# Weight blocks split in halves, and a new order of additions, dilated heads and last squares, in a two-layer decoder step

## What was changed

- Weight blocks are loaded, copied and subtracted in two halves of 1024 columns. A half has its own load, counted by its own semaphore; TensorE waits for a half before its first product. Where products go through a block by output columns (`grp`, `mo`, `f*d2`), a load waits for the whole old block and a product for both halves.
- The scaled group outputs `zF` get eight places in `xs_flat` in place of two in `tmp`, and one wait of ScalarE goes.
- In the memory output projection (`mo`) and ahead of it, and around the first dilated query block (`dq`), splits are moved behind additions, tile copies or attention steps.
- The masking of dilated heads is a function of its own; the last heads and samples come in another order on VectorE, which also copies the last turned keys.
- TensorE sums the last squares: first the GpSimd sum of seven, then the eighth directly, ahead of the second group of output transposes.

```diff
@@ block.sync
             def load_block(n):
-                if n >= NSPLIT:
-                    eng.wait_ge(half_used, 2 * (n - NSPLIT + 1))
...
-                eng.dma_start(raw_as(n % NSPLIT, src.shape[1]), src).then_inc(raw_in[n % NSPLIT], 16)
+                nk = src.shape[1]
+                for half in range(2):
+                    if n >= NSPLIT:
+                        eng.wait_ge(half_used, 2 * (n - NSPLIT) + (2 if by_columns(n - NSPLIT) else 1 + half))
+                    ks = slice(half * nk // 2, (half + 1) * nk // 2)
+                    eng.dma_start(raw_as(n % NSPLIT, nk)[:, ks, :], src[:, ks, :]).then_inc(raw_in[n % NSPLIT][half], 16)
@@ block.scalar
-                landed(eng, n, more)
-                nc.scalar.activation(whi[:, n % NSPLIT, :], raw[:, n % NSPLIT, :], ACT.Copy).then_inc(hi_ready, 1)
+                for half in range(2):
+                    landed(eng, n, half, more)
+                    nc.scalar.activation(half_block(whi, n, half), half_block(raw, n, half), ACT.Copy).then_inc(hi_ready, 1)
...
             def high_items(gen, l):
+                upto(N0[f"mo{l}"] + 3)
                 for i in range(4):
-                    upto(N0[f"mo{l}"] + min(i + 3, 5))
                     for j in range(2):
                         high_tiles(gen, 4 * i + 2 * j, G0[f"mo{l}"] + 2 * i + j)
+                    if i:
+                        upto(N0[f"mo{l}"] + min(i + 3, 5))
...
-                    eng.wait_ge(h_ready, 8 + (2 * gi - 1 + j if gi else 0))
                     eng.wait_ge(acc_free, g)
...
-                        last = nc.scalar.activation(zF[:, j, m, :], acc[:, 2 * (g % 2) + m, 0:T], ACT.Copy, scale=gains[:, c:c + 1])
+                        last = nc.scalar.activation(zF[:, 2 * gi + j, m, :], acc[:, 2 * (g % 2) + m, 0:T], ACT.Copy, scale=gains[:, c:c + 1])
@@ block.tensor
                 for i in range(nb):
-                    block_ready(n + i, nmore)
                     for k in range(8):
+                        if k % 4 == 0:
+                            block_ready(n + i, k // 4, nmore)
...
+            def final_statistics(of, first):
+                for c in range(3):
+                    tn = P if c < 2 else TS
                     for m in range(2):
+                        last = mm(ab[0:tn, 3, 300 + c:301 + c], of[:, m, c * P:c * P + tn], ones[:, 0:1],
+                                  start=first and c == m == 0, stop=not first and m == 1, skip_group_check=True)
+                return last
...
+                if k == 1:
+                    eng.wait_ge(sq_added, 7 * SQ0["final"] + 6)
+                    final_statistics(ssq, True)
+                    eng.wait_ge(sq_ready, 8 * SQ0["final"] + 8)
+                    final_statistics(sq, False).then_inc(stat_ready, 1)
                 eng.wait_ge(y_ready, 4 * j + 4)
-                if k == 3:
-                    statistics(STAT["final"], 0, 3)
@@ block.vector
-                eng.wait_ge(hi_ready, more + (n + 1))
-                v.tensor_tensor(wlo[:, n % NSPLIT, :], raw[:, n % NSPLIT, :], whi[:, n % NSPLIT, :].bitcast(F32),
-                                ALU.subtract).then_inc(lo_ready, 1)
+                for half in range(2):
+                    eng.wait_ge(hi_ready, more * 2 + (2 * n + half + 1))
+                    v.tensor_tensor(half_block(wlo, n, half), half_block(raw, n, half), half_block(whi, n, half).bitcast(F32),
+                                    ALU.subtract).then_inc(lo_ready, 1)
...
                 for i in range(4):
-                    upto(N0[f"mo{l}"] + i + 2)
                     for j in range(2):
                         block_used(N0[f"mo{l}"] + i, half=1 + j)
                         add_x(G0[f"mo{l}"] + 2 * i + j, 4 * i + 2 * j)
                         if i + j:
                             low_tiles(f"ffn{l}", 4 * i + 2 * j - 2)
+                        if i == 0 and j == 0:
+                            upto(N0[f"mo{l}"] + 3)
+                        if i == 2 and j == 0:
+                            upto(N0[f"mo{l}"] + 4)
...
+            dil_masked(6)
             dil_max(6)
+            dil_masked(7)
+            dil_probabilities(6)
             dil_max(7)
-            dil_probabilities(6)
             dil_turned()
+            dil_finish(6)
             dil_probabilities(7)
-            dil_finish(6)
             dil_turned()
-            dil_finish(7)
             v.memset(PTzD, 0.0)
             eng.drain()
             dil_samples_max(0)
+            dil_finish(7)
             dil_samples_probabilities(0)
             dil_samples_turned(0)
+            dil_last_key_copied()
             dil_samples_max(1)
             dil_samples_probabilities(1)
             eng.wait_ge(vrep_in, 16 * TS)
             dil_samples_rows(0)
+            dil_samples_turned(1)
             following(eng, t_ready)
             samples_out(acc[:, 0, 0:P], NH, 0)
-            dil_samples_turned(1)
@@ block.gpsimd
-                for j in range(1, 8):
+                for j in range(1, 7 if gen == "final" else 8):
```

More of the change, by code:

```diff
@@ L203, in trunk @@
         stage_u = kv_flat[:, 0:1024]
-        zF = tmp[:, 0:4 * T].rearrange("p (j m t) -> p j m t", j=2, m=2)
+        zF = xs_flat[:, 0:16 * T].rearrange("p (j m t) -> p j m t", j=8, m=2)
         gain_rows = att[:, 2048:2304]
@@ L212, in trunk @@
         Pn = tmp[:, 1152:1536]
-        PT = tmp[:, 1536:1920]
+        PT = tmp[:, 1552:1936]
         Pm = tmp[:, 0:1024].rearrange("p (a q j) -> p a q j", a=2, q=2)
@@ L233, in trunk @@
         ident_in, gains_in, mask_in = sem("ident_in"), sem("gains_in"), sem("mask_in")
-        raw_in = [sem(f"raw_in{i}") for i in range(NSPLIT)]
+        raw_in = [[sem(f"raw_in{i}_{half}") for half in range(2)] for i in range(NSPLIT)]
         hi_ready, lo_ready = sem("hi_ready"), sem("lo_ready")
@@ L252, in trunk @@
         scored = sem("scored")
+        own_keys = sem("own_keys")
         kt_ready, kt_free = sem("kt_ready"), sem("kt_free")
@@ L370, in cached_landed, with landed, half_block, by_columns @@
             eng.wait_ge(cached_in[CACHED_SLOT[key]], CACHED_LAND[key])
-        def landed(eng, n, more=0):
-            eng.wait_ge(raw_in[n % NSPLIT], more * 4 + 16 * (n // NSPLIT + 1))
+        def landed(eng, n, half, more=0):
+            eng.wait_ge(raw_in[n % NSPLIT][half], more * 4 + 16 * (n // NSPLIT + 1))
+        def half_block(buf, n, half):
+            return buf[:, n % NSPLIT, half * BLK // 2:(half + 1) * BLK // 2]
+        def by_columns(n):
+            name = [p for p, nb, _ in PHASES if nb and N0[p] <= n][-1]
+            return name in ("grp", "mo0", "mo1", "f0d2", "f1d2")
         xg = xs_flat[:, 0:DC * T].rearrange("p (m t) -> p m t", m=DC)
@@ L396, in load_block @@
                 src = weight_source(n)
-                eng.dma_start(raw_as(n % NSPLIT, src.shape[1]), src).then_inc(raw_in[n % NSPLIT], 16)
+                nk = src.shape[1]
[4 more added lines that the diff above has]
+                    eng.dma_start(raw_as(n % NSPLIT, nk)[:, ks, :], src[:, ks, :]).then_inc(raw_in[n % NSPLIT][half], 16)
             def loop_blocks(name, turns, per, source):
-                with eng.Fori(0, turns) as i:
+                peeled = 1 if by_columns(N0[name] - 1) else 0
+                for j in range(per * peeled):
+                    load_block(N0[name] + j)
+                with eng.Fori(peeled, turns) as i:
                     for j in range(per):
                         n = N0[name] + j
-                        eng.wait_ge(half_used, 2 * per * i + 2 * (n - NSPLIT + 1))
                         src = source(i, j)
-                        eng.dma_start(raw_as(n % NSPLIT, src.shape[1]), src).then_inc(raw_in[n % NSPLIT], 16)
+                        for half in range(2):
+                            eng.wait_ge(half_used, 2 * per * i + 2 * (n - NSPLIT) + 1 + half)
+                            ks = slice(4 * half, 4 * half + 4)
+                            eng.dma_start(raw_as(n % NSPLIT, 8)[:, ks, :], src[:, ks, :]).then_inc(raw_in[n % NSPLIT][half], 16)
             def cols(w, k0, nk, c):
@@ L561, in mem_attention @@
                 samples_exp(0)
-                upto(mo + 3)
                 samples_exp(1)
@@ L672, in _ @@
             side_copy(SIDE["kt"], stage)
+            upto(N0["dq"])
             side_copy(SIDE["kt"] + 1, stage2[0:TS, 0:MEMD])
-            upto(N0["dq"] + 1)
             for m in range(0, DC, 2):
@@ L678, in _ @@
                 high_tiles("mix1", m)
+                if m == 2:
+                    upto(N0["dq"] + 1)
             def dil_exp(h):
@@ L696, in dil_keys @@
                     eng.wait_ge(s_ready, NH_MEM + (NH - 2 if b == 0 else NH))
-                for part in range(2):
+                for part in range(1 if b == TS - 1 else 2):
                     g = gk + 2 * b + part
                     eng.wait_ge(turned, TURN0["dk"] + 2 * b + part + 1)
-                    if part:
+                    if part == (b < TS - 1):
```

(51 more changed lines are left out.)

## The program it belongs to

```python
def trunk(x, mem_k, mem_v, pool_buf, win_k, win_v):
    for l in range(DEPTH):                                   # DEPTH = 2
        if l == N_A_LAYERS:                                  # shared keys and values, once
            hkv = _rmsnorm(x, norm_kv)
            k_new = (hkv @ w_k_shared).reshape(n, t, N_KV_HEADS, HEAD_DIM)
            v_new = (hkv @ w_v_shared).reshape(n, t, N_KV_HEADS, HEAD_DIM)
        h = _rmsnorm(x, norm_mix[l])
        if l < N_A_LAYERS:
            u = h @ pool_w_in[l]
            u_ext = u if pool_buf is None else jnp.concatenate([pool_buf[l], u], axis=1)
            x = x + _pool_mix(u_ext, t, pool_w_group[l], pool_scale[l]) @ pool_w_out[l]
        else:
            x = x + _dilated_mix(h, dil_w_q[j], dil_w_o[j], attend)
        x = x + _mem_attend(_rmsnorm(x, norm_mem_q[l]), mem_k[l], mem_v[l], mem_w_q[l], mem_w_o[l])
        h = _rmsnorm(x, norm_ffn[l])
        x = x + (silu(h @ ffn_w_gate[l]) * (h @ ffn_w_up[l])) @ ffn_w_down[l]
    return _rmsnorm(x, norm_final)
```

## Baseline

| | before |
|---|---|
| median of 3 runs (range) | 2376.31 us (2375.81 to 2376.61) |
| the profiled execution | 2376.49 us, span 2374.6 us |
| TensorE (PE) busy | 2319.3 us (98%) |
| VectorE (DVE) busy | 1308.8 us (55%) |
| ScalarE (ACT) busy | 911.1 us (38%) |
| GpSimd (POOL) busy | 114.4 us (5%) |
| mean granted TensorE clock | 0.994 |
| PE busy in 0 to 60 us (start) | 46.0 us |
| PE busy in 330 to 400 us (memory attention, layer 0) | 65.1 us |
| PE busy in 1000 to 1200 us (feed-forward) | 200.0 us |
| PE busy in 1400 to 1460 us (last dilated heads, samples) | 52.6 us |
| PE busy in 1460 to 1520 us (dilated output projection) | 55.0 us |
| PE busy in 1520 to 1560 us (memory attention, layer 1) | 35.8 us |
| PE busy in 2340 us to the end | 26.8 us |

### Profiler output for the unedited kernel

One profiled execution on the slowest core, in us unless ns is written; L12 is line 12 of the kernel. 1 busy time (PEld: TensorE's weight loads), 2 busy tenths in 40 slices (PEclk: granted clock), 3 DMA queues, 4 the chain that ended last, 5 costly groups with the idle time before them and its releaser, 6 DMA issues.

```text
span 2374.6 us, 44090 instructions
## 1 busy us (share of the span) xinstructions
PE 2319.3 (98%) x19160; PEld 2283.6 (96%) x19160; DVE 1308.8 (55%) x1310; ACT 911.1 (38%) x777; POOL 114.4 (5%) x131
## 2 busy tenths in 40 slices
PE   7999999999999999999999999989999999999998
PEld 6899998999999999999999998889999999999998
DVE  7578555655445554455546764565554455544554
ACT  6433444433333333333444334543333333333333
POOL 0000111100000000000101021120000000000001
PEclk9999999999999999999999999999999999999999
DMA  7565664555555555555556456545555555555553
GB/s 240 195 195 170 222 201 172 165 181 183 179 177 177 177 178 182 185 179 177 178 187 209 152 199 232 178 155 183 177 177 177 180 183 181 180 178 177 177 180 123
DMA packets 376208, 433.22 MB, mean 182 GB/s; under 512 B 7936, under 2 KB 344144, under 8 KB 375582
## 3 DMA queue, kind: packets, MB, share of 16 engines
q1 hardware_dynamic: 365838, 397.50, 51.2%
q0 software_dynamic: 9552, 33.68, 4.0%
q10 hardware_dynamic: 720, 0.58, 0.1%
HBM read 426.21 MB, written 6.45 MB: 182 GB/s over the span
## 4 chain that ended last, share of the span: by engine, by line
PE 88%; issue 4%; DVE 3%; DMA 2%; ACT 2%; POOLq 1%; DVEq 0%; POOL 0%; SPq 0%; ACTq 0%
PE acc L757 28%; PE acc L759 28%; PE acc L758 28%; DVE wlo L1233 1%; POOLq L1835 1%; ACT whi L456 1%; DMA raw<-in_pool_w_out 1%; PE ab L1004 0%; PE acc L835 0%; PE acc L856 0%; DMA raw<-in_dil_w_q 0%; PE acc L836 0%; PE acc L837 0%; DMA raw<-in_mem_w_v 0%; DMA raw<-in_mem_w_k 0%
## 5 line engine op out<-in xcount | busy, mean ns | idle before, releaser
L1233 DVE TENSOR_TENSOR wlo<-raw,whi 128x2048 fp32r<-128x2048 f32 x372 | 851.5, 2291 | 592.4 <-ACT whi L456 571.2
L757 PE MATMUL acc<-xs,whi 128*128 128x264 f32 (+1 forms) x3776 | 1081.6, 286 | 6.8 <-DVE x L1288 3.1
L759 PE MATMUL acc<-xs,wlo 128*128 128x264 f32 (+1 forms) x3776 | 1073.4, 284 | 0.0
L758 PE MATMUL acc<-xs,whi 128*128 128x264 f32 (+1 forms) x3776 | 1072.7, 284 | 0.0
L456 ACT ACTIVATE whi<-raw 128x2048 fp32r<-128x2048 f32 x372 | 710.3, 1912 | 897.6 <-DMA raw<-in_ffn_w_up 327.8
L757 PEld LDWEIGHTS acc<-xs,whi 128*128 128x128 f32 x3776 | 709.9, 188 | 8.3 <-DVE x L1288 3.8
L759 PEld LDWEIGHTS acc<-xs,wlo 128*128 128x128 f32 x3776 | 713.6, 189 | 0.0
L758 PEld LDWEIGHTS acc<-xs,whi 128*128 128x128 f32 x3776 | 711.2, 188 | 0.3
L757 PE MATMUL acc<-hA,whi 128*128 128x264 f32 (+1 forms) x1216 | 347.0, 285 | 6.0 <-ACT tmp L656 2.1
L759 PE MATMUL acc<-hA,wlo 128*128 128x264 f32 (+1 forms) x1216 | 345.7, 284 | 0.0
L758 PE MATMUL acc<-hA,whi 128*128 128x264 f32 (+1 forms) x1216 | 344.9, 284 | 0.0
(11 more groups left out here) (289 smaller groups left out, 1152.1 us busy)
## 6 DMA issues: line engine op xcount, KB each, us to landing
raw<-in_ffn_w_gate SPq DMA_DIRECT2D x88, 1024.0 KB, 5.0
raw<-in_ffn_w_up SPq DMA_DIRECT2D x88, 1024.0 KB, 5.0
raw<-in_ffn_w_down SPq DMA_DIRECT2D x88, 1024.0 KB, 5.3
raw<-in_dil_w_q SPq DMA_DIRECT2D x24, 1024.0 KB, 5.0
raw<-in_pool_w_in SPq DMA_DIRECT2D x16, 1024.0 KB, 5.3
raw<-in_pool_w_out SPq DMA_DIRECT2D x16, 1024.0 KB, 5.4
raw<-in_mem_w_v SPq DMA_DIRECT2D x8, 1024.0 KB, 7.8
raw<-in_mem_w_k SPq DMA_DIRECT2D x8, 1024.0 KB, 5.1
```

The lines of the kernel that those rows point to most:

```text
L757: mm(out, w_hi, hi_, start=first, stop=False)
L758: mm(out, w_hi, lo_, start=False, stop=False)
L759: return mm(out, w_lo, hi_, start=False, stop=last)
L1233: v.tensor_tensor(wlo[:, n % NSPLIT, :], raw[:, n % NSPLIT, :], whi[:, n % NSPLIT, :].bitcast(F32), ALU.subtract).then_inc(lo_ready, 1)
```

## Forecast, written ahead of the run

The prediction took TensorE to bound the kernel, busy 2319.3 of 2374.6 us. Its terms summed to some 14 us, taken as 13 for a little lost to next waits, giving 2363.5 us, range 2357 to 2369.

## On the chip

The edit saved 0.91% of the run time.

The changed kernel takes 2354.04 us (median of 4 runs, 2353.1 to 2354.8) against 2376.06 us before (4 runs), a ratio of 0.9909 with a 95% interval from 0.9891 to 0.9926. The predicted 2363.5 us and its range of 2357 to 2369 us lie above it. The profiled execution has a span of 2352.3 us (2374.6 before).

What follows compares the result with a forecast made beforehand.

Steps and rivals of the forecast that it cites:

- the tiles of the memory output projections: Memory output projections, with the first tiles of the dilated queries: about 2.5 us won together.
- The price of waits: Whole kernel: everything the change can move lies in the 55 us in which TensorE is idle, spread over the transitions.
- The sign of the dilated heads: Reordered dilated heads and samples: of some 5.5 us of waits, the largest 1.9 us, 2.5 us are won back.
- The output projection of the dilated attention: Dilated output projection: half a copy runs beside half a subtraction, taking nearly 0.9 us off a period; 3.5 us won.
- The scaled group outputs: Scaled group outputs: with their own place they no longer wait for the pooled splits; about 2 of 2.1 us won.
- The start: First projection: halves take about 2 us off its 4.1 us wait behind a whole copy and a whole subtraction.
- The end: End of the kernel: statistics no longer stand behind the GpSimd addition and two groups of transposes; 1.5 us won.
- The cost that would have made it slower: Loops: two further waits per block, 372 blocks, each hold TensorE's queue about 0.02 us; costs 15 us; chance of slower 0.03.

Runs made afterwards that it cites:

- the first three experiments: Kernel before with only memory-attention order moved: 2365.56 us; kernel before with only halves: 2366.06 us; changed kernel with old dilated heads and samples order: 2349.33 us.

## Looking back

### Why the prediction was wrong

It forecast a faster kernel, and rightly, but 13 us where 22 were measured. The main cause of the measured gain is that weight splits no longer stand in the way, and it has two parts of nearly equal size. With only the splits around the memory attention moved behind it, and whole blocks, the kernel took 2365.56 us, 11.2 us less than before; with only the half-size loads, copies and subtractions, and every order as before, it took 2366.06 us, 10.7 us less. That the two add up to nearly the whole 22.0 us is partly chance: beside them the change has the new places of the scaled group outputs, worth 2 to 4 us in the traces, and a new order of the last dilated heads, which took 4.7 us away.

**The step that failed most: the memory attention had no term in the sum at all.** Only the tiles of the memory output projections had one, 2.5 us together with the first dilated queries. The memory attention gave 9.0 us in the traces (1.6 of them just ahead of any moved split, where the clock fell behind a wait of 2.5 us before and did not fall behind one of 1.2 us after), the memory output projections 4.8, and the stretch with the first dilated queries 2.5. The list of waits showed 3.2 and 2.9 us for the turned probabilities in the two layers; the prediction passed them over. In VectorE's fixed order two subtractions of 2.29 us stood inside the chain of the attention, for blocks that TensorE needed only afterwards. TensorE waited for the probabilities behind the first of them, and behind that wait its granted clock was 0.50: in layer 0, 64 small products took 3.20 us in place of 1.87. With only the order of the splits changed, the wait was 1.0 us, the clock stayed at 1.00, and the attention and output projection of the two layers were together 12.3 us shorter, again with the 1.6 us of clock in them. With only the halves, the wait was still 3.0 us.

The Trainium skill, in "TensorE: Matmul & The Clock Gate", Part 1: The HAM clock gate, says that the engine's clock has two states, half and full rate, and that idling brings it to the lower one. The trace agrees: 1.00 before the wait, 0.50 behind it. That it need not come to this behind a shorter wait shows where the program is the same: behind 2.54 us for turned memory keys the clock was 0.50 in the execution before and 1.00 in the one with the order alone changed.

In the memory output projection, additions into `x` and GpSimd's sums of squares stood behind splits: TensorE waited 1.1 and 0.8 us for them in each layer, and with the order changed neither wait is left.

**The price of waits was read from idle time only.** The prediction said that all that can be won lies in the 55 us in which TensorE is idle. Of the 22.3 us by which the span fell, 17.1 were idle time and 5.2 were busy time, products that had run at the lower clock after a wait.

**The sign of the dilated heads was wrong.** The new order of heads and samples was taken as 2.5 us won; the stretch became 6.4 us longer (44.9 us; 39.2 in the changed kernel with the old order). The prediction counted the waits that the order might remove and did not follow the engines that it holds. VectorE takes the maximum of the last head after the probabilities of the one before; this turns the earlier head's probabilities about 1.5 us sooner. But ScalarE has the exponentials of the last head ahead of its next copy of keys, and TensorE waited 3.5 us for that copy, at half the clock afterwards. With this one exchange undone the kernel took 2349.37 us, with the whole old order of heads and samples 2349.33 us: both some 4.7 us less than the change as made. So without that exchange the change wins 27 us, and the rest of the new order wins nothing that these times show.

**The output projection of the dilated attention was right in mechanism and a little too small:** 3.5 us were expected, 4.7 measured in the traces, 4.2 with the halves alone. The half of a copy (0.96 us) stands where 1.81 us stood, and the waits for additions, 2.5 us in this stretch before, are gone. But of the nearly 0.9 us that a period was to lose it lost 0.50 (7.05 to 6.55 us), since the two half subtractions take 2.65 us where the whole one took 2.29; the last section shows what they collide with.

**The scaled group outputs were about right against the trace before.** The prediction took 2 us from one wait of 2.1 us. From the pooling's first product to the end of that stretch TensorE took 122.95 us before and 120.67 in the changed kernel, 2.3 us less. With the order alone changed and with the halves alone, where the wait is still there, it took 124.5 us: there the clock fell behind the wait, so that the same step was worth 3.8 us.

**The start failed in its mechanism.** The first projection was to begin 2 us earlier, since its wait ran behind a whole copy and a whole subtraction; it began at 17.21 us instead of 16.64. Its wait ends with VectorE's first split tiles, and in VectorE's order these stand behind both halves of the first block's subtraction, 2.36 us together, as they stood behind the whole one of 2.29. Halving could save there only the 0.39 us that VectorE waited for the copy; the subtraction itself began later, at 14.30 us instead of 13.80, because the transposes ahead of it came later (the fourth group by 0.5 us). They did so in the traces of two other kernels with halves too, but not in that of the kernel with the one exchange undone; why is not settled. Up to the pooling 2.7 us were won all the same, but with only the order changed, which up to there is the program of before, the trace was 1.4 us ahead too. So the expected 2 us came, but not where they were expected and partly without the change: luck.

**The pooling output projection had no term either.** It gave 1.4 us, and took 95.39 us in each trace with halves.

**The end gave 1.1 us where 1.5 were expected.** The sums of squares come before the second group of transposes, as expected, but they take 2.12 us in two parts instead of 0.98 in one.

**The cost that would have made it slower did not come.** The feed-forward stretch of layer 0 is 773.35 us after the change and was 773.47 us before: the added waits and half-size splits cost nothing there, as the prediction said from the even starts of the matmuls.

What stays open: in the kernels with halves TensorE stood for 1.6 to 2.2 us in the middle of the sample products in three of the four traces, with no releaser shown. In each of the three the profile's DMA records have a load of 16 KB of instructions at that moment, and TensorE goes on 1.4 to 1.5 us after that load ends; that it waits there for its own program is a guess that no run tests. The gain of the new order of the first dilated queries (0.6 us in the traces) is within what equal programs differ by.

### What to carry to other kernels

Work for later (splits, copies, prefetch) put into an engine's fixed list delays whatever stands behind it, so ask of each piece which consumer is waiting at that moment, and move it behind the last link of a chain; halving such a piece does not help if both halves stay in that place. When an order is changed on one engine, follow it through the next engine's list to the copy that the busiest engine waits for: here one exchange of two operations cost 4.7 us. And price a wait of a few microseconds of TensorE with what follows it, not by its length; where that differs between executions of one program, one trace of each kernel is not enough to price a step of 1.5 us.

### What the runs showed of the hardware

After a wait of 3.2 us (memory attention) or 3.5 us (dilated heads), TensorE's granted clock was 0.50 for a few microseconds; after waits of 1.0 and 1.2 us in the reordered kernel it stayed at 1.00. It is not a fixed price: with the one exchange undone it fell behind two waits of 1.9 and 1.8 us, in the execution that was profiled. And it is not the same in every execution: behind the wait of 2.05 us for the scaled group outputs it stayed at 1.00 in the trace of the kernel before and fell to 0.50 in those of the order alone and of the halves alone; behind the wait of 2.54 us for turned keys it was the other way round between before and order alone. The seven executions of the kernel before that were timed beside the first three experiments took 2372.47 to 2379.26 us, the longest two at the lowest mean clock (0.994, against 0.997 in the shortest).

A GpSimd addition that overlapped a VectorE subtraction of two tensors waited for it. In the memory output projection of the kernel before, GpSimd's timeline is:

```profile
407.18 1.33 POOL L1834 TENSOR_TENSOR ssq<-ssq,sq 128x528 f32<-128x528 f32 x1 [28.68 <-ACT sq L503]
413.54 3.29 POOL L1834 TENSOR_TENSOR ssq<-ssq,sq 128x528 f32<-128x528 f32 x1 [5.04 <-ACT sq L503]
```

and VectorE's:

```profile
413.36 2.28 DVE L1233 TENSOR_TENSOR wlo<-raw,whi 128x2048 fp32r<-128x2048 f32 x1
```

The same addition took 3.29 us beside a subtraction of 2.28 us and 1.33 us without one, and ScalarE's next square waited 2.65 us for it. The Trainium skill, in "SBUF — State Buffer", SBUF: two separate sides, says that a VectorE operation with two SBUF inputs and a GpSimd operation that reads SBUF take a shared pair of ports one after the other. The trace agrees with its number: the addition ended at 416.83 us, 1.19 us behind the end of the subtraction, so nearly all of it came afterwards.

In the changed kernel it also went the other way, in the dilated output projection: the subtraction comes earlier in the period, while GpSimd's addition still runs. GpSimd, and then VectorE's two halves:

```profile
1475.22 1.33 POOL L1882 TENSOR_TENSOR ssq<-ssq,sq 128x528 f32<-128x528 f32 x1 [5.22 <-ACT sq L521]
...
1476.13 1.51 DVE L1265 TENSOR_TENSOR wlo<-raw,whi 128x1024 fp32r<-128x1024 f32 x1 [2.48 <-ACT whi L474]
1477.57 1.21 DVE L1265 TENSOR_TENSOR wlo<-raw,whi 128x1024 fp32r<-128x1024 f32 x1
```

The half that began beside the addition took 1.51 us, the one behind it 1.21. Before, the addition had ended at 1481.66 us and the subtraction began at 1482.09. This is most of what the period there fell short of the forecast.

Halving was cheap here: a half subtraction took 1228 ns on average (a whole one 2291), a half copy 1055 ns (1912), and a load of 512 KB of gate weights landed in 3.5 us (1024 KB: 5.0). Over the whole kernel VectorE was busy 21 us longer and ScalarE 51, with overlaps at the edges of neighbouring instructions counted once.
